# The SSD convolution of x: by channel over its own input, with TensorE transposes to the token layout

**Profiler page.** How to read it: one execution, slowest core, us unless ns; L and a number is a source line. 1 busy time by engine, 2 the same in 40 slices (tenths; PEclk the granted TensorE clock), 3 DMA queues, 4 the chain that set the end, 5 groups by cost and what they waited for, 6 DMA issues and landing times.

```text
span 1297.4 us, 19943 instructions; the slowest of 8 cores (1289.9 to 1297.4 us)
## 1 busy us (share of the span) xinstructions
PE 1165.4 (90%) x6874; PEld 568.4 (44%) x6874; DVE 576.5 (44%) x767; ACT 482.0 (37%) x870; POOL 310.1 (24%) x285
## 2 busy tenths in 40 slices
PE   1889999989999999777757999999999999989886
PEld 1435565544655545233323444444444444434332
DVE  2544017740067730388973555234323333334555
ACT  3535436664356653678842334110111111011221
POOL 9601018830178731155560000000000000000000
PEclk9989989999999999878978999999999999999888
DMA  9424200000211265000004822800700080001111
GB/s 174 139 65 50 34 1 2 2 1 1 34 18 21 31 130 115 1 0 1 1 1 134 183 81 36 127 1 1 122 1 1 6 141 1 1 6 60 65 66 65
DMA packets 44816, 62.29 MB, mean 48 GB/s; under 512 B 9632, under 2 KB 34208, under 8 KB 44720
## 3 DMA queue, kind: packets, MB, share of 16 engines
q0 software_dynamic: 33072, 28.87, 16.1%
q1 hardware_dynamic: 11648, 32.14, 7.4%
HBM read 81.49 MB, written 8.39 MB: 69 GB/s over the span
## 4 chain that ended last, share of the span: by engine, by line
PE 82%; DVE 5%; issue 5%; ACT 4%; DMA 3%; POOL 1%; DVEq 0%; ACTq 0%; POOLq 0%; SPq 0%
PE P L1038 12%; PE P L1014 12%; PE P L1022 12%; PE P L876 4%; PE P L947 4%; PE P L728 4%; PE P L756 4%; PE P L956 4%; PE P L632 4%; PE P L625 4%; PE P L712 3%; DMA arena<-w_in 2%; PE P L757 2%; DVE arena L1260 2%; PE P L909 2%
## 5 line engine op out<-in xcount | busy, mean ns | idle before, releaser
L1038 PE MATMUL P<-arena 128*128 128x512 bf16 x704 | 168.2, 397 | 15.0 <-DVE arena L1347 14.4
L1593 ACT ACTIVATE arena<-P 128x512 f32<-128x512 f32 x88 | 52.2, 597 | 334.4 <-PE P L1014 334.4
L1014 PE MATMUL P<-arena 128*128 128x512 bf16 x704 | 166.3, 379 | 0.0
L1022 PE MATMUL P<-arena 128*128 128x512 bf16 x704 | 166.3, 379 | 0.0
L1339 DVE TENSOR_TENSOR arena<-arena,P 128x512 bf16<-128x512 f32 x88 | 60.2, 688 | 226.1 <-PE P L1022 222.8
L1038 PEld LDWEIGHTS P<-arena 128*128 128x128 bf16 x704 | 67.4, 101 | 113.2 <-issue 53.0
L1347 DVE TENSOR_TENSOR arena<-arena,P 128x512 f32<-128x512 f32 x128 | 87.2, 686 | 55.8 <-PE P L1038 55.8
L1022 PEld LDWEIGHTS P<-arena 128*128 128x128 bf16 x704 | 68.9, 98 | 83.0
L1014 PEld LDWEIGHTS P<-arena 128*128 128x128 bf16 x704 | 68.7, 98 | 82.6 <-issue 0.7
L603 POOL DMA_DIRECT2D arena<-w_gate x4 | 3.7, 920 | 346.5 <-PE P L1038 225.2
L625 PE MATMUL P<-arena 128*128 128x512 bf16 (+1 forms) x240 | 51.0, 368 | 24.3 <-DMA arena<-w_in 18.2
(11 more groups left out here) (197 smaller groups left out, 1849.4 us busy)
## 6 DMA issues: line engine op xcount, KB each, us to landing
arena<-x SPq DMA_DIRECT2D x32, 512.0 KB, 4.4
out<-arena SPq DMA_DIRECT2D x16, 512.0 KB, 2.6
arena<-w_in POOLq DMA_DIRECT2D x12, 512.0 KB, 8.1
arena<-w_out SPq DMA_DIRECT2D x8, 512.0 KB, 7.0
arena<-w_gate POOLq DMA_DIRECT2D x2, 1536.0 KB, 15.8
arena<-w_up POOLq DMA_DIRECT2D x2, 1536.0 KB, 24.3
arena<-w_down POOLq DMA_DIRECT2D x2, 1536.0 KB, 30.8
arena<-w_gate POOLq DMA_DIRECT2D x2, 1280.0 KB, 14.5
```

What stands on the lines that cost most here:

```text
L1014: mm = pe.matmul(P[bg][:, :], lhsT=wgs[sl][:, kc, f * 128:(f + 1) * 128], rhs=u2T[:, kc, tg * 512:(tg + 1) * 512], start=kc == 0, stop=kc ...
L1022: mm = pe.matmul(P[bu][:, :], lhsT=wus[sl][:, kc, f * 128:(f + 1) * 128], rhs=u2T[:, kc, tg * 512:(tg + 1) * 512], start=kc == 0, stop=kc ...
L1038: mm = pe.matmul(P[4 + dh][:, :], lhsT=hb[:, f, j * 128:(j + 1) * 128], rhs=wds[sl][:, f, dh * 512:(dh + 1) * 512], start=f == 0, stop=f = ...
```

**Timings so far.**

| | before |
|---|---|
| median of 3 runs | 1300.61 us (1298.7 to 1301.09) |
| profiled execution | 1298.89 us |
| span of its slowest core | 1297.4 us |
| TensorE busy | 1165.4 us (90%) |
| VectorE busy | 576.5 us (44%) |
| ScalarE busy | 482.0 us (37%) |
| GpSimd busy | 310.1 us (24%) |
| chain that ended last | TensorE 82%, VectorE 5%, ScalarE 4% |

**Computes.**

```python
xbc = silu(causal_dwconv(xbc, conv_w, conv_b))          # 4 taps, per channel
xs, b_in, c_in = split(xbc, [1024, 1280])               # 16 heads x 64, 2 groups x 128, 2 x 128
# chunks of 128 tokens; cs = cumsum(dt * a); xdt = xs * dt
cb     = einsum('bclgn,bcsgn->bclsg', c_c, b_c)         # needs B and C by channel
y_diag = einsum('bclsgj,bcsgjp->bclgjp', cb[..., None] * lmat, xdt)   # needs x by token
states = einsum('bclgn,bcgjpn->...', b_c, xdt * decay)  # needs B and x by token
```

**Modification.** x too is convolved by channel, 512 tokens at a time, and ScalarE adds the bias and writes SiLU's result over the stage's own input in `pre`. The token groups go from the last to the first, because a group reads three columns of the one ahead of it. TensorE transposes x and B tile by tile into two PSUM banks (6 and 7), and VectorE copies each tile of 640 columns to `xb_all`. The transposes stand behind token groups 3, 2 and 0. The row of biases and its load are gone.

```diff
+        CT_ORDER = (4, 5, 0, 1, 2, 3)
+        TRS = [(), (16, 15, 14, 13), (12, 11, 10, 9), (), (8, 7, 0, 1, 6, 5, 2, 3, 4)]
+        for gi, cl in zip((4, 3, 2, 1, 0), TRS):
+            for ct in CT_ORDER:
+                for g in range(2):
+                    CONV[g].append(("cv", ct, gi))
+                if zleft:
+                    CONV[1].append(("z", zleft.pop(0)))
+            for c in cl:
+                for g in range(2):
+                    CONV[g].append(("tr", c))
...
# TensorE
-                    c, part = e[1], e[2]
-                    n, o = tn(c), toff(c)
-                    for j in (range(4) if part == 0 else (4,)):
-                        ccg = g * 4 + j if j < 4 else 8 + g
-                        dst = P[bk][:n, j * 128:(j + 1) * 128] if j < 4 else P[bk][:n, 0:128]
-                        for k in range(4):
-                            pe.matmul(dst, lhsT=pre[:, j, o + k: o + k + n], rhs=diag_s[:, ccg, k, :], start=k == 0, stop=False)
-                        mm = pe.matmul(dst, lhsT=ones_bf[0:1, 0:n], rhs=cbrow_bf[0:1, ccg * 128:(ccg + 1) * 128], start=False, stop=True)
-                    mm.then_inc(s_cmm, 1)
+                    ct, gi = e[1], e[2]
                     o, n = GRP[gi]
+                    ccg = g * 4 + ct if ct < 4 else 2 * ct + g
                     for k in range(4):
                         mm = pe.matmul(P[bk][:, 0:n], lhsT=diag_s[:, ccg, k, :], rhs=pre[:, ct, o + k: o + k + n], start=k == 0, stop=k == 3)
+                    mm.then_inc(s_cvmm, 1)
+            def conv_transposes(g, c):
+                n, o, t = tn(c), toff(c), TR_ORDER.index(c)
+                gi = (c + 3) // 4
+                pe.wait_ge(s_cv, 30 * g + (4 - gi) * 6 + 6)
+                if t >= 2:
+                    pe.wait_ge(s_xb, 17 * g + t - 1)
+                for j in range(5):
+                    src = pre[:, j, 3 + o: 3 + o + n] if j < 4 else BT[:, o:o + n]
+                    tr = pe.transpose(out=Pb[6 + t % 2][:n, j * 128:(j + 1) * 128], in_=src, identity=ident_bf[:, :])
+                tr.then_inc(s_ctr, 1)
...
# VectorE, ahead of each chunk loop
+                for t, c in enumerate(TR_ORDER):
+                    n = tn(c)
+                    dve.wait_ge(s_ctr, 17 * g + t + 1)
+                    dve.tensor_copy(out=xb_all[:n, c, :], in_=Pb[6 + t % 2][:n, 0:640]).then_inc(s_xb, 1)
...
# ScalarE
-                    if part == 0:
-                        act.activation(out=xs_all[:n, c, :], in_=P[bk][:n, :], func=AF.Silu).then_inc(s_cev, 1)
-                    else:
-                        act.activation(out=btm_all[:n, c, :], in_=P[bk][:n, 0:128], func=AF.Silu).then_inc(s_cev, 1)
+                    dst = pre[:, ct, 3 + o: 3 + o + n] if ct < 4 else (BT if ct == 4 else CT)[:, o:o + n]
+                    act.wait_ge(s_cvmm, 30 * g + (4 - gi) * 6 + CT_ORDER.index(ct) + 1)
+                    act.activation(out=dst, in_=P[bk][:, 0:n], func=AF.Silu, bias=cbcol[:, ccg:ccg + 1]).then_inc(s_cv, 1)
```

**Predicted.** TensorE was taken to bound both convolution stages; each falls by 41 - 14 - 1 - 14 = 12 us, or 13, two save about 25 us, less 2 us for the clock: 1277 us, range 1266 to 1288.

**After the run.** New time over old: 0.9739, so faster.

The changed kernel takes 1265.93 us (median, 1264.79 to 1267.92) where the kernel before, beside it, takes 1300.85 us: a ratio of 0.9739, 95% interval 0.9719 to 0.9758, or 35 us less.

What follows compares the result with a forecast made beforehand.

Steps and rivals of the forecast that it cites:

- the copy's time: VectorE's copy of each transposed tile out of PSUM: about 0.83 us for 640 columns, setting the transposes' pace.
- What bounds the stage: Both convolution stages: TensorE is the limit, 85 by-token blocks every 0.48 us, about 41 us; ScalarE stays below at 0.69 us.
- What goes: By-token products in each stage: 41 us removed, replaced by sixteen wide x units, 14 us, and four short units, about 1 us.
- What is added: Each stage: 85 transposes and 17 VectorE copies, holding TensorE 14 us, of which the last nine tiles about 8.4 us.
- The clock: Behind the stages: sparser transpose tails may bring the lower clock (0.56) twice and for longer; 2 us given back.
- The feared case: Chunk loops behind both tails: TensorE at half clock well into them, costing over 25 us, kernel 1305 us; chance of slower 0.02.

**Why the prediction came near, and what it didn't see.**

**The main cause.** The kernel fell from 1300.85 to 1265.93 us because the 170 one-row bias products of the by-token convolution are gone. Among products of 128 rows, such a product isn't run back to back: a block of four tap products and a bias row took 0.49 us on TensorE, which bounds both convolution stages. With the bias product made of 128 rows, and but for zeroing its operand nothing else of the kernel before changed, the block took 0.28 us, the first stage 32.2 us instead of 49.5 us, and the kernel 1261.9 us. The change's own first stage takes 32.3 us. That the two agree is chance, because they get there in different ways. With the bias left out altogether the block took 0.22 us, the stages were 22.0 and 21.7 us shorter, 43.7 us together (170 x 0.26 us are 44 us), and the kernel took 1253.9 us. The wide products and transposes that the change has in place of the narrow products cost 4.8 and 3.9 us more than those do without a bias (stages of 32.3 and 60.8 us against 27.5 and 56.9 us). That leaves 35 us, the gain measured. So all of the gain comes from the bias rows, whose work ScalarE now does within its SiLU, and the wide products with their transposes give some of it back.

**Where the forecast ended up.** The forecast was 1277 us, 24 us below the kernel before, with a range from 1266 us; the kernel came 35 us below, at the lower edge of that range. The limit and what takes time on it were read rightly; the gain was forecast a third too small, mostly for one term, the copy's time.

**What bounds the stage: right.** The prediction read TensorE as the limit and the block's 0.48 us from its period, 41 us a stage for the 85 blocks, and expected ScalarE to stay behind at 0.69 us against 0.87 us per wide unit. The trace after has 0.69 and 0.87 us.

**What goes: right in size, its cause not seen.** The prediction took out the 41 us of blocks as a whole, for 15 us of wide products, which fits the traces; it didn't ask which part of a block costs the time. The rows that it read held the cause: four tap products span 0.40 us with a last one of about 0.22 us, 0.06 us apart, so four of them account for half of the 0.48 us, and the row for the rest. The Trainium skill's page TensorE: Matmul & The Clock Gate, section Why this matters for your kernels, says that a single product of 32 rows takes the same time as one of 128. The trace agrees on the duration, 0.22 us either way. Of the cost in a stream that sentence says nothing, and there the two differ: a block with a 32-row product took 0.49 us, with a 128-row one 0.28 us.

**What is added: the mis-sized term.** The prediction put VectorE's copy of a transposed tile at about 0.83 us, scaled by columns from a copy of f32 out of PSUM (0.69 us for 512), and so the transposes at 14 us a stage. The copy from bf16 to bf16 took 0.49 us, two early sets 1.9 us each and the last nine tiles 6.1 us: 9.8 us, which is 4 us less, twice. The Trainium skill's page VectorE: DVE Perf Modes, section The perf-mode tier table, has `tensor_copy` out of PSUM at up to twice the plain rate, and Why PSUM operands drop a tier says 1x for fp32. The trace agrees: 0.49 us for 640 columns of bf16 against 0.69 us for 512 of f32. With an instruction of 0.82 us in the copy's place, nearly the size assumed, the stages took 36.0 and 64.3 us and the kernel 1273.1 us, 27 us less than before, where the prediction's stages save 25 us. The 7 us between that kernel and the changed one are this term's part of the 11 us between the forecast of 1277 us and the result.

**The clock: half right.** The prediction gave back 2 us, for a lower clock behind the sparser tails. Behind the first stage the clock falls to 0.56 as it did before, and the first loop keeps its length (93.9 and 93.7 us). Behind the second it falls where it hadn't. Busy time by stretch there, before and then after, core 3 of each, PEclk third from the end:

```profile
357.50:362.50 5.00, 4.15 (x40) 2.27 (x39) 1.33 (x3) 2.90 (x6) 2.05 (x4) 1.00 0.12 5
```

```profile
320.00:325.00 5.00, 4.10 (x28) 1.94 (x29) 1.13 (x2) 1.75 (x2) 1.98 (x3) 0.58 0.09 3
325.00:330.00 5.00, 5.00 (x21) 2.15 (x20) 2.52 (x4) 1.34 (x4) 3.08 (x3) 0.74 0.77 102
```

What follows the second stage takes 1.1 us longer, 936.7 against 935.6 us. The feared case, half clock well into both loops, didn't come: it passed within about 10 us. So about 1 us of the 2 us wasn't needed. The remaining 3 us or so of the 11 us lie in the stages: even with the slow copy they were 13.5 and 14.3 us shorter than before, where the forecast had 12 to 13 each. No run takes these 3 us apart.

**What to carry to other kernels.**

When a group of products has a period longer than its members' spacing, look for the member that breaks the stream, before replacing the group. Here it was a bias product of one row among products of 128: padding it with zero rows to 128 gave by itself as much as the rewrite. Padding to 32 rows gave nothing, and products of 80 rows needed none. A copy out of PSUM is priced from a row of the same operation with the same types at both ends: for 640 columns of bf16 the copy took 0.49 us and a scalar_tensor_tensor 0.82 us, and for 512 columns of f32 the copy took 0.69 us.

**What the runs showed of the hardware that was not expected.**

- A bf16 product of 1 or 32 rows between products of 128 rows cost about 0.26 us of TensorE's time (block 0.49 us, four tap products alone 0.22 us); with 128 rows it cost 0.056 us. Its own duration, 0.22 us, is the same in all three forms and shows nothing of it. Products of 80 rows among products of 128 weren't held up: four of them and the change to the next product took 0.056 us each.
- Where the forms are alike, TensorE sustains a new 128-column product with new weights every 0.056 us, though each load of weights is shown with 0.10 us.
- The clock stayed at full behind the first stage in the kernel with 128-row bias products, and fell to 0.56 there in the kernel with one-row products and in the changed one. The first loop took 91.2 us there against 93.9 and 93.7 us; without the bias products, where the clock fell for a shorter time (0.81 and 0.85 in two stretches of 5 us on core 3), it took 92.0 us. Why the clock stayed up isn't shown.
